# Combine of expert outputs in three bf16 parts instead of two fp32r parts, and the second gates built during attention

**Profile.** How to read it: one execution, slowest core, us unless ns; L and a number is a source line. 1 busy time by engine, 2 the same in 40 slices (tenths; PEclk the granted TensorE clock), 3 DMA queues, 4 the chain that set the end, 5 groups by cost and what they waited for, 6 DMA issues and landing times.

```text
span 1964.1 us, 35824 instructions
## 1 busy us (share of the span) xinstructions
PE 1797.0 (91%) x14450; PEld 1055.8 (54%) x14450; DVE 627.8 (32%) x1281; ACT 487.0 (25%) x1047; POOL 303.2 (15%) x373
## 2 busy tenths in 40 slices
PE   5999779889999999999869997798899999999994
PEld 2455668655555555555434667785555555555552
DVE  1223676451222222222122337763522222222222
ACT  1233453331111111111112334432311111111111
POOL 0110315028700000000001105050385000000000
PEclk8999898999999999999979997898999999999997
DMA  9846300256999999999476350003579999999990
GB/s 383 308 163 234 124 5 3 74 201 276 392 396 398 392 396 397 392 399 397 196 264 255 115 185 2 5 3 106 203 317 401 385 404 390 401 400 390 395 395 24
DMA packets 93035, 518.65 MB, mean 264 GB/s; under 512 B 12132, under 2 KB 17892, under 8 KB 35972
## 3 DMA queue, kind: packets, MB, share of 16 engines
q1 hardware_dynamic: 81024, 505.64, 64.8%
q10 hardware_dynamic: 11908, 11.55, 1.8%
HBM read 515.27 MB, written 1.90 MB: 263 GB/s over the span
## 4 chain that ended last, share of the span: by engine, by line
PE 82%; DVE 10%; ACT 2%; issue 2%; DVEq 2%; DMA 1%; PEldq 1%; PEld 0%; SPq 0%; ACTq 0%
PE P L1320 23%; PE P L753 19%; PE P L1356 12%; PE P L1302 9%; PE P L1368 6%; PE P L978 6%; DVE W L1886 3%; DVE PR L1886 2%; DVE ring L1886 1%; PE P L1340 1%; DMA ring<-in_ada_w 1%; PE P L779 1%; PE P L793 1%; PE P L1285 1%; DVE small L1886 1%
## 5 line engine op out<-in xcount | busy, mean ns | idle before, releaser
L1320 PE MATMUL P<-ring,PR 128*64 128x512 f32 x2080 | 457.6, 592 | 2.1 <-DVE PR L2426 1.4
L1320 PEld LDWEIGHTS P<-ring,PR 128*64 128x64 f32 x2080 | 151.4, 137 | 295.3 <-issue 295.3
L753 PE MATMUL P<-ring,hT 128*128 128x512 f32 (+2 forms) x640 | 251.7, 553 | 5.9 <-issue 2.3
L1356 PE MATMUL P<-W,z 128*64 128x512 f32 x1040 | 237.5, 599 | 2.3 <-ACT z L1805 2.3
L1886 DVE TENSOR_TENSOR y_parts<-P,y_parts 128x512 fp32r<-128x512 f32 x130 | 83.8, 686 | 339.3 <-ACT y_parts L1814 339.3
L753 PEld LDWEIGHTS P<-ring,hT 128*128 128x128 f32 x640 | 117.1, 192 | 135.5 <-issue 127.5
L1302 PE MATMUL P<-z,PR 128*128 128x128 bf16 x2080 | 178.2, 220 | 0.8 <-DVE z L1886 0.8
L1302 PEld LDWEIGHTS P<-z,PR 128*128 128x128 bf16 x2080 | 135.5, 98 | 52.9 <-issue 52.9
L2430 DVE SCALAR_TENSOR_TENSOR PR<-P,small,PR 128x256 f32<-128x256 f32 x65 | 43.3, 666 | 356.3 <-ACT PR L1800 356.3
L1814 ACT ACTIVATE y_parts<-P 128x512 fp32r<-128x512 f32 x130 | 70.5, 595 | 324.8 <-PE P L1356 324.8
L1368 PE MATMUL P<-y_parts,onehot_turned 128*128 128x512 f32 x520 | 138.6, 410 | 6.3 <-DVE y_parts L1886 6.3
(11 more groups left out here) (376 smaller groups left out, 2094.8 us busy)
## 6 DMA issues: line engine op xcount, KB each, us to landing
ring<-in_moe_w_gu SPq DMA_DIRECT2D x130, 2048.0 KB, 10.7
W<-in_moe_w_down SPq DMA_DIRECT2D x130, 1024.0 KB, 9.4
ring<-in_ada_w SPq DMA_DIRECT2D x24, 2048.0 KB, 10.4
ring<-in_w_in SPq DMA_DIRECT2D x20, 1024.0 KB, 10.8
ring<-in_w_out SPq DMA_DIRECT2D x4, 2048.0 KB, 9.9
ring<-in_shared_w_gu SPq DMA_DIRECT2D x2, 2048.0 KB, 9.0
ring<-in_w_in SPq DMA_DIRECT2D x4, 672.0 KB, 5.0
PR<-in_gdn_conv ACTq DMA_DIRECT2D x6, 384.0 KB, 12.5
```

Source lines behind the costliest of these rows:

```text
L753: return pe.matmul(out, lhsT, rhs, start=start, stop=stop)
L1320: last = pe.matmul(P[64 * s:64 * s + 64, gb, :], xe[i][:, k, 64 * s:64 * s + 64], v3(ring[s0 + s][:, :], KD)[:, k, :], start=k == 0, stop= ...
L1356: last = pe.matmul(P[64 * s:64 * s + 64, xy[h], :], aeT[i][:, f, 64 * s:64 * s + 64], down[s0 + s][:, f, 512 * h:512 * h + 512], start=f = ...
```

**Starting point.**

| what | value |
|---|---|
| time, median of 3 | 1965.7 us (1962.01 to 1965.94) |
| the profiled execution's own time | 1965.94 us |
| its span | 1964.1 us |
| PE (TensorE matmul) busy | 1797.0 us, 91% |
| PEld (weight load) busy | 1055.8 us, 54% |
| DVE (VectorE) busy | 627.8 us, 32% |
| ACT (ScalarE) busy | 487.0 us, 25% |
| POOL (GpSimd) busy | 303.2 us, 15% |
| DMA | 518.65 MB, mean 264 GB/s |

**Computes.**

```python
def trunk_layer(x, mods, lp, cache):
    sh1, sc1, g1, sh2, sc2, g2 = mods
    h = rmsnorm(x, lp['norm1']) * (1.0 + sc1) + sh1
    mix, ctx_tensors = token_mixers(h, lp, cache)
    x = x + g1 * mix
    h = rmsnorm(x, lp['norm2']) * (1.0 + sc2) + sh2
    x = x + g2 * moe_ffn(h, lp)
    return x, ctx_tensors
...
def expert_block(args):
    tok_b, e = args
    return swiglu(x[tok_b], w_gu[e], w_down[e])
y = lax.map(expert_block, (row_tok.reshape(n_blocks, MOE_BLOCK), block_e)).reshape(rows, D)
return jnp.zeros_like(x).at[row_tok].add(y * row_w[:, None])
```

**Patch.** The result of a pair is now split into three bf16 parts: y_hi (ScalarE), the rest in float32 (VectorE), y_mid (ScalarE, from the rest) and y_lo (VectorE, rest minus y_mid). The turned one-hot matrix is bf16 too. The combine makes 12 matmuls instead of 8. The gather, which writes the PSUM banks that held the result, waits for the rest instead of for y_lo. The fp32r buffers are gone. Apart from that, the gates g2 are built with g1 in the eight steps of attention, one gate tile in each step (before: one in each of the first four, for g1 alone), and no longer between the second norm and the routing; their buffer has twice the size.

```diff
--- before.py
+++ after.py
@@ -110,7 +109,7 @@
 
 
 
-GATES = [[(w, q, n) for q in range(2) for n in range(2)] for w in range(2)]
+GATES = [(w, q, n) for w in range(2) for q in range(2) for n in range(2)]
 ATTEND = [(g, h) for g in range(2) for h in range(HEADS)]
 KINDS = ["gdn", "rwkv"]
 
@@ -176,7 +175,7 @@
     t += [(("score", g, h), "A") for g, h in ATTEND[0:2]] + [(("modT", l, 2), "V")]
     for i, (g, h) in enumerate(ATTEND):
         t += [(("pT", g, h), "V")] + [(("score",) + q, "A") for q in ATTEND[i + 2:i + 3]]
-        t += [(("gate",) + q, "A") for q in GATES[0][i:i + 1]] + [(("mla", g, h), "V")]
+        t += [(("gate",) + GATES[i], "A"), (("mla", g, h), "V")]
         t += [(("half", l + 1, 0, 0), "A")] if i == 3 and ahead_parts(l) else []
     t += [(("qkT", g, s), "A") for g in range(2) for s in range(2)]
     t += [(("row", g, d), "A") for g in range(2) for d in range(2)]
@@ -196,7 +195,6 @@
     t += [(("mixT", g, n), "A") for g in range(2) for n in range(2)]
     t += [(("out", n, g), "V") for n in range(2) for g in range(2)]
     t += [(("h2", g, n), "VA"[g]) for g in range(2) for n in range(2)]
-    t += [(("gate",) + q, "A") for q in GATES[1]]
     t += [(("route", g), "A") for g in range(2)]
     t += [(("rows", g, n), "A") for g in range(2) for n in range(2)]
     t += [(("pos",), "V")]
@@ -313,11 +311,9 @@
         X = sb("x", 2 * D)
         HT = sb("hT", KD * 2 * T)
         Z = sb("z", 6144)
-        GB = sb("gateB", 2048)
+        GB = sb("gateB", 4096)
         SP = sb("small_params", 3088)
         SM = sb("small", 1796)
-        YR = ctx.enter_context(nc.sbuf_tensor("y_parts", [128, 2 * D], F32R))
-        OHT = ctx.enter_context(nc.sbuf_tensor("onehot_turned", [128, 4 * T], F32R))
         most = ctx.enter_context(nc.sbuf_tensor("more_blocks", [128, 1 + 2 * MORE], I32))
         P = ctx.enter_context(nc.psum_tensor("P", [128, 8, 512], F32))
 
@@ -342,7 +338,7 @@
         x = v3(X[:, :], 2)
         hT = v3(HT[:, :], KD)
         z = v3(Z[:, 0:2 * P_IN], 2)
-        gateB = GB[:, :].rearrange("p (g n) -> p g n", g=2)
+        gateB = GB[:, :].rearrange("p (w g n) -> p w g n", w=2, g=2)
 
 
         o = 0
@@ -458,7 +454,8 @@
 
         down = [v3(W1[:, 2048 * s:2048 * s + 2048], 2) for s in range(SLOTS)]
         xe = [v3(PR[:, 1024 * i:1024 * i + 1024], KD) for i in range(2)]
-        y_hi, y_lo = v3(YR[:, 0:D], 2), v3(YR[:, D:2 * D], 2)
+        y_rest = v3(PR[:, 2048:3072], 2)
+        y_hi, y_mid = (v3(PR[:, o:o + 512].bitcast(BF16), 2) for o in (3072, 3584))
         sg = [PR[:, 6144 + 256 * i:6400 + 256 * i] for i in range(2)]
         act_ = [PR[:, 6656 + 256 * i:6912 + 256 * i] for i in range(2)]
         rows = v3(PR[:, 2048:4096], 2)
@@ -468,7 +465,7 @@
         o = 0
         moe = {}
         for name, w in [("chosen", 128), ("pos", 128), ("cnt", 64), ("actT0", 256), ("actT1", 256),
-                        ("oh0", 128), ("oh1", 128), ("ow0", 256), ("ow1", 256), ("actT_0", 256), ("actT_1", 256),
+                        ("oh0", 128), ("oh1", 128), ("ow0", 256), ("ow1", 256), ("tT0", 384), ("tT1", 384), ("y_lo", 512),
                         ("first", 64), ("over", 64), ("scan", 64), ("slot", 64), ("hold", 64),
                         ("hit", 64 * MORE // 2), ("eid", MORE), ("off", MORE), ("sum", MORE)]:
             moe[name] = Z[:, o:o + w]
@@ -478,8 +475,10 @@
         chosen, pos = v3(moe["chosen"], 2), v3(moe["pos"], 2)
         oh = [v3(moe[f"oh{i}"].bitcast(BF16), 2) for i in range(2)]
         ow = [v3(moe[f"ow{i}"], 2) for i in range(2)]
-        aeT = [v3(moe[f"actT_{i}"], 2) for i in range(2)]
-        ohT = [v3(OHT[:, 2 * T * i:2 * T * i + 2 * T], 2) for i in range(2)]
+        tT = [moe[f"tT{i}"] for i in range(2)]
+        aeT = [v3(t[:, 0:256], 2) for t in tT]
+        ohT = [v3(t[:, 256:384].bitcast(BF16), 2) for t in tT]
+        y_lo = v3(moe["y_lo"].bitcast(BF16), 2)
         slot_w = sm["slot_w"]
         xs = v3(PR[:, 2048:4096], 2)
         xs1 = v3(W1[:, 0:2048], 2)
@@ -563,6 +562,8 @@
         t_ready = sem("turned_ready")
         y_full = sem("y_full")
         hi_ready = sem("y_hi_ready")
+        rest_ready = sem("y_rest_ready")
+        mid_ready = sem("y_mid_ready")
         lo_ready = sem("y_lo_ready")
         w_full = sem("slot_weights_full")
         w_ready = sem("slot_weights_ready")
@@ -949,10 +950,9 @@
                     last.then_inc(filled, 1)
                     for q in ATTEND[n + 2:n + 3]:
                         score(*q)
-                    if n == 0:
-                        pe.wait_ge(mod_ready, 2 * l + 1)
-                    for q in GATES[0][n:n + 1]:
-                        gate(*q)
+                    if n % 4 == 0:
+                        pe.wait_ge(mod_ready, 2 * l + 1 + n // 4)
+                    gate(*GATES[n])
                     b = tile(l, ("mla", g, h))
                     need(l, ("pT", g, h))
                     for q in range(nk):
@@ -1232,9 +1232,6 @@
 
 
                 to_columns("h2", 3)
-                pe.wait_ge(mod_ready, 2 * l + 2)
-                for q in GATES[1]:
-                    gate(*q)
                 need(l, ("h2", 0, 1))
                 need(l, ("h2", 1, 1))
                 w = v3(piece("router")[:, 0:KD * EXPERTS], KD)
@@ -1294,7 +1291,7 @@
 
                     pe.wait_ge(oh_ready, n + 1)
                     if free is not None:
-                        pe.wait_ge(lo_ready, 2 * free)
+                        pe.wait_ge(rest_ready, 2 * free)
                     pe.nop().then_inc(narrow_turns, 1)
                     for k in range(KD):
                         for q, part in enumerate((rows_hi, rows_mid, rows_lo)):
@@ -1364,7 +1361,7 @@
                     pe.nop().then_inc(narrow_turns, 1)
                     for g in range(2):
                         for h in range(2):
-                            for part in (y_hi, y_lo):
+                            for part in (y_hi, y_mid, y_lo):
                                 last = pe.matmul(P[:, sums[2 * g + h], :], ohT[i][:, g, :], part[:, h, :], start=False,
                                                  stop=True, skip_group_check=True)
                     return last
@@ -1620,18 +1617,15 @@
                     act.drain()
                     act.nop().then_inc(prob_ready, 1)
 
-                def spread_gate(w, q, h):
-                    name = ("gate", w, q, h)
-                    dst = gateB[:, q, 512 * h:512 * h + 512].rearrange("p (q k) -> p k q", k=4)
-                    done(act.activation(dst, v3(f(l, name), 4), ACT.Copy), name)
-
                 attend(0)
                 attend(1)
                 for n in range(8):
                     if n + 2 < 8:
                         attend(n + 2)
-                    for q in GATES[0][n:n + 1]:
-                        spread_gate(*q)
+                    w, q, h = GATES[n]
+                    name = ("gate", w, q, h)
+                    dst = gateB[:, w, q, 512 * h:512 * h + 512].rearrange("p (q k) -> p k q", k=4)
+                    done(act.activation(dst, v3(f(l, name), 4), ACT.Copy), name)
                     if n == 3 and ahead_parts(l):
                         stage_ada(l + 1, 0)
 
@@ -1812,6 +1804,9 @@
                     act.wait_ge(y_full, n + 1)
                     for h in range(2):
                         act.activation(y_hi[:, h, :], P[:, xy[h], :], ACT.Copy).then_inc(hi_ready, 1)
+                    for h in range(2):
+                        act.wait_ge(rest_ready, 2 * n + (h + 1))
+                        act.activation(y_mid[:, h, :], y_rest[:, h, :], ACT.Copy).then_inc(mid_ready, 1)
 
                 def main_pair(p, u, final=False):
                     n = base + p
@@ -1846,7 +1841,8 @@
                     act.drain()
                     for sm_ in (xT["A"], w_ready, silu_e, t_ready):
                         act.nop().then_inc(sm_, n)
-                    act.nop().then_inc(hi_ready, 2 * n)
+                    for sm_ in (hi_ready, mid_ready):
+                        act.nop().then_inc(sm_, 2 * n)
 
                 for j0, j1 in MORE_STEPS:
                     with act.If(2 * j0 < more_here):
@@ -2335,7 +2331,7 @@
                     for g in range(2):
                         name = ("out", n, g)
                         cols = slice(512 * n, 512 * n + 512)
-                        tt(xs[:, g, cols], f(l, name), gateB[:, g, cols], ALU.mult)
+                        tt(xs[:, g, cols], f(l, name), gateB[:, 0, g, cols], ALU.mult)
                         dve.drain()
                         done(tt(x[:, g, cols], x[:, g, cols], xs[:, g, cols], ALU.add), name)
                         dve.drain()
@@ -2434,7 +2430,10 @@
                 def y_parts(n):
                     for h in range(2):
                         dve.wait_ge(hi_ready, 2 * n + (h + 1))
-                        tt(y_lo[:, h, :], P[:, xy[h], :], y_hi[:, h, :], ALU.subtract).then_inc(lo_ready, 1)
```

(10 more changed lines are left out.)

**Forecast.** The prediction took TensorE to bound the expert loop. From 1965.7 us it added 37 us for the combine and 4 us for the splitting, and took off 4 us for the moved gates: 2003 us, 80% within 1993 to 2015.

**Effect.** Change in run time: +2.2%.

The changed kernel takes 2007.89 us (median of 4, 2004.43 to 2010.19), the kernel before 1963.86 us: a ratio of 1.0221, 95% interval 1.0204 to 1.0236. It is 44 us slower.

The account below looks back on a forecast made before the run.

Parts of the forecast that it names:

- TensorE is the bound, though DMA is near full: Expert loop: TensorE busy all of a 100 us stretch, DMA queues also near full; work added per pair goes straight into time.
- The price of the combine: Combine in the expert loop: 12 bf16 matmuls at 213 to 232 ns, 0.54 to 0.76 us more per pair; 37 us taken.
- bf16 is cheaper than fp32r, but not by enough: Combine: lighter bf16 operands, at most 232 ns against 252 ns per matmul, don't pay for four more passes.
- The rival: Combine: bf16 matmuls near 165 ns with hidden weight loads, combine stays 2.0 us, time 1961 us; faster given 0.04.
- The longer splitting hides in the loop and lies bare three times: Splitting before the combine: two added steps hide behind gate and up matmuls, except at three combines, 3 x 1.2 = 4 us.
- The moved gates give back 4 us: Between norm and routing: 3.72 us of ScalarE copies leave each layer, about half returns in attention; 4 us gained over two layers.

**Why the prediction was right, and which of its terms were not.**

**Main cause.** The kernel got slower because each pair of experts now needs 12 passes of 512 columns through TensorE in the combine instead of 8, and TensorE bounds the expert loop. The combine went from 2.02 to 2.68 us, the pair from 15.92 to 16.58 us, and 65 pairs make 43 of the 44 us. Two runs show it. With one of the three bf16 parts left out of the matmuls and all the splitting kept, the time fell from 2007.9 us to 1960.0 us and a pair to 15.72 us. With the longer splitting alone in the kernel before, and its 8 fp32r matmuls, a pair stayed at 15.92 us and the time rose to 1968.3 us only, against 1963.4 us for the kernel before in the runs beside it.

**TensorE is the bound, though DMA is near full: right.** Its busy time is 100.00 of 100 us before and after. Over 400 us of the loop the DMA queues moved 395 GB/s at 15.92 us a pair; when the pair got longer (16.58 us), the rate fell to 380 GB/s, and with one part left out of the matmuls (15.72 us) it rose to 401 GB/s.

**The price of the combine: right in mechanism, taken too low.** The prediction gave 0.54 to 0.76 us per pair, 35 to 49 us, and chose 37 us, which is 0.57 us per pair or 216 ns for each of the 12 matmuls. The trace has 0.66 us, 43 us. In the changed kernel the matmuls do start 215.5 ns apart ((1548.56 - 1546.19) / 11). What the 37 us left no room for is the end: from the start of the last matmul to the start of the down projection it is 0.31 us, 0.1 us more than one such step, and over 65 pairs that is the 6 us that were missing. The Trainium skill, "TensorE: Matmul & The Clock Gate", section "Wait — 56ns, not 53.3ns?", gives a start-to-start of 215.7 ns at 512 columns with the clock at its full rate; the trace agrees, with 215.5 ns.

**bf16 is cheaper than fp32r, but not by enough: right.** At equal count, 8 bf16 matmuls shorten the pair by 0.20 us against 8 fp32r ones, 25 ns for each on average. The third part costs 0.86 us. The rival, in which the fp32r matmul was so slow because of its weight load that 12 bf16 ones would fit in the same 2.0 us, needed 165 ns each, and 215.5 ns were measured. Its forecast of 1961 us also left out the 4 us of the longer splitting.

**The longer splitting hides in the loop and lies bare three times: right.** Predicted 4 us; alone it made 4.9 us (interval of the ratio 1.0012 to 1.0047), with 1.38 us more at a bare combine by the chain. In the changed kernel TensorE waits 3.5 us ahead of each of the three, and 2.1 us in the kernel before, so 4.2 us.

**The moved gates give back 4 us: wrong.** The prediction saw 3.72 us of ScalarE copies leave the chain before the routing in each layer, let about half of it come back in attention, and booked the other half as gain. The half that comes back was about right: in layer 1 attention held TensorE 18.20 us with all the gates in it and 16.58 us with half of them, 1.6 us more. The gain is what failed. With the gates put back into the changed kernel, its ratio to the kernel before was 1.022, as with them moved, and the stretch from the second norm's transposes to the first gather was 38.99 us and 38.5 us in the two layers, against 38.67 us and 39.1 us without them. So the stretch hardly gained from the move, and with the 1.6 us that came back in attention these traces make it a cost of 1 to 2 us per layer rather than a gain of 2 us. The timed runs are too wide to show either.

The prediction left out what the gate matmuls did for TensorE. In both kernels its clock had fallen by the end of the second norm's transposes, which stand behind a wait of 4.22 us. With the gate matmuls behind the transposes TensorE worked on, and the granted clock was 1.00 again at the router's matmuls. In layer 0, without them, the router's matmuls began 2.24 us sooner and the wait for VectorE's routing (2.27 us) went away, 4.5 us in all. But TensorE idled for 2.26 us ahead of the router, its granted clock stayed at 0.50, the router's matmuls took 7.06 us instead of 3.68 us and the transposes behind them 3.03 us instead of 1.92 us: 4.5 us lost. Busy time by stretch, of the changed kernel:

```profile
420.00:429.00 9.00, 8.36 (x40) 8.39 (x41) 3.46 (x23) 2.69 (x6) 0.00 (x0) 0.50 0.40 147
430.00:444.00 14.00, 14.00 (x37) 6.44 (x36) 12.53 (x26) 4.28 (x8) 10.62 (x6) 1.00 0.32 133
```

and of the kernel before, in the stretch of the same matmuls:

```profile
417.00:423.00 6.00, 6.00 (x56) 6.00 (x55) 1.86 (x14) 5.22 (x9) 0.00 (x0) 1.00 0.32 87
```

The columns are the stretch and its length, then the busy time of TensorE, weight loads, VectorE, ScalarE and GpSimd, the granted clock, and the share and rate of the DMA. 0.50 is 1.2 GHz, 1.00 is 2.4 GHz. The Trainium skill, "TensorE: Matmul & The Clock Gate", section "What's actually happening", says that "the default state is throttled, and activity releases the throttle"; this trace agrees, with 0.50 behind the idle time and 1.00 from 430 us on, in the shared expert's dense matmuls. Buying the clock back with work didn't pay here: with matmuls of no use in the gates' place the kernel took 2012.3 us. The router's matmuls were back at 3.68 us, but they started later by what those took, and the stretch got only 0.8 us shorter in layer 0 and 3.2 us longer in layer 1, where TensorE's wait for the routing came back (2.08 us) and a fall of the clock behind it. That stretch of layer 0 was 1.2 us shorter than with the real gates (37.8 against 38.99 us), and this is what the ScalarE copies of 3.72 us were worth there.

The wait for the routing, about 2.2 us with the gates in their old place, is a second thing that the prediction didn't see. In the kernel before it was followed by half the clock in layer 0 (stretch 41.4 us) and not in layer 1 (38.4 us). With the longer splitting alone it was the other way round (38.99 and 42.2 us), and with only the combine changed neither layer lost the clock. Moving the gates took this wait away. How often the clock falls behind it, and so what that is worth over many executions, a few profiles can't say.

**The sum.** Predicted 37 + 4 - 4 = 37 us on top of 1965.7 us, 2003 us. By the traces the combine makes 43 us, the splitting 4 us and the gates between 0 and 4 us, 47 us or somewhat more, against 44 us measured. The term of the combine was 6 us too low and the gates' 4 us weren't there: both erred to the same side, by 10 us or more. That the forecast still came within 5 us is luck in part: the kernel before was 2 us faster than the table had it, and the measured difference is at least 3 us smaller than its parts. This remainder stays open. Outside the two loops the profiled executions differ by 0.8 us only, but this is made of larger differences of both signs: up to the second norm's transposes of layer 0 the changed kernel took 4.9 us longer (415.3 against 410.4 us), from there to the gather 2.7 us less, and from the last down projection to the end 2.3 us less, although its last combine starts 1.4 us later behind that projection. The 4.9 us are not the moved gates alone, as with the gates put back it was 415.5 us; a part is the clock (16 matmuls at 277 us took 1.95 us in the kernel before and 3.62 us in the changed one).

**What to carry to other kernels.**

When a loop is bound by TensorE, count passes times columns: at the full clock a bf16 matmul of 512 columns took 215.5 ns here, close to one column per cycle, so a third bf16 part can only pay if what it replaces costs more than its passes (here 8 fp32r matmuls cost 0.20 us more than 8 bf16 ones, and the third part 0.86 us). Extra element-wise steps in this loop were free where they hid behind the next matmuls, and cost their latency where a matmul followed directly (1.4 us each time). Before counting work taken out of a chain as a gain, look whether it was what brought TensorE's clock back up: here 4.5 us gained and 4.5 us lost to the clock hung on the same few matmuls. And compare a stretch over several traces before reading a gain from one: this one varied by 3 us between kernels that are the same there.

**What the runs showed of the hardware.**

The same router matmuls took 3.68 us or 7.06 us, by whether matmuls stood just ahead of them or an idle time of 2.26 us. Ahead of that, in both kernels, TensorE had idled for 4.22 us and worked for 3 to 4 us on transposes. An idle time of TensorE of about 2 us could be followed by half the clock or not. The routing's last matmuls took 1.30 us behind waits of 1.61, 2.20, 2.22 and 2.27 us, and 2.19 to 2.37 us behind waits of 2.08, 2.17 and 2.22 us, in kernels that differ little in this stretch: the length of the wait alone doesn't decide it.

The DMA queues had a busy share of 0.98 in the expert loop of the kernel before, at 395 GB/s over 400 us, and still moved 401 GB/s when a pair got 0.20 us shorter. The longer splitting alone, at the old pair time, moved 397 GB/s over the same 400 us.
